# A decoder trunk on eight cores: an S5 loop rebuilt, and all adaLN modulations taken by TensorE in pairs of slots

### Which function is being tuned?

```python
def trunk(x, c, s5_re, s5_im, conv_buf, ffn_buf, p):          # depth 2
    mods = (silu(c) @ p['w_ada'] + p['b_ada']).reshape(n, DEPTH, 2, 3, D_MODEL)   # 12*1024 columns
    for i in range(DEPTH):
        shift, scale, gate = mods[:, i, 0, 0], mods[:, i, 0, 1], mods[:, i, 0, 2]
        h = x * (1 + scale) + shift
        m = s5_mixer(h, ...) if i == 0 else short_conv_mixer(h, ...)
        x = layer_norm(ALPHA * x + gate * m)
        shift, scale, gate = mods[:, i, 1, 0], mods[:, i, 1, 1], mods[:, i, 1, 2]
        f = conv_ffn(x * (1 + scale) + shift, ...)            # up, causal conv of 3, gelu(gate) * val, down
        x = layer_norm(ALPHA * x + gate * f)

def s5_mixer(h, ...):
    u = h @ w_in                                              # 64 groups of 16 channels
    a_bar = exp(lam * dt); b_bar = (a_bar - 1) / lam * b      # complex, 64 states in each group
    states = scan(s[t] = a_bar * s[t-1] + b_bar @ u[t])
    y = gelu(real(c @ states) + d * u)
    z = y @ w_glu
    return z[:D] * sigmoid(z[D:]), states[-1]
```

### What was edited?

- The 5 slots that GpSimd and VectorE summed within FFN 0 are gone; TensorE takes all 32. Six are taken one by one at the start, 14 in pairs in the S5 loop (one pair in each of its first 7 blocks), 12 in the norms, two pairs in each of the first three. A pair takes 6 matmuls of 128 columns for each of 8 row blocks of the weights (L470 had one of 384 columns for each slot), and the sum over the four quadrants is made by two small matmuls instead of three transposes and a reduction.
- In the S5 loop VectorE makes the tables of blocks 2 to 7 (GpSimd those of 0 and 1), gets the earlier state first and starts the scans from it, and leaves four planes of products to TensorE, which sums them in the output matmuls; the block that multiplied C by the state (L1163 to L1169) is gone, and the rotations are wider and fewer instructions. The state inputs are matmuls of 32 rows, four side by side, straight from UW.
- Before the loop VectorE takes 5 of 8 rows of blocks of the earlier tokens' modulation (GpSimd took 3, ScalarE 5, now 3), and the powers' tables are half as large.
- Seven GLU units run their first seven row blocks ahead of the last S5 output; all eight PSUM banks are used for GLU. The GLU slots are loaded in plain order through the ring.
- In the norms the centring, squaring and scaling go in quarters instead of halves; the last norm multiplies by its gain ahead of the variance and writes y to a packed tile.

The diff, cut to its core:

```diff
-ADA_LOOP = (2, 1, 1, 1, 1, 1, 1, 1)
-ADA_TAIL = 2
-ADA_NORM = (4, 4, 2)
-N_POOL = 5
-ADA_S5 = ADA_FIRST + sum(ADA_LOOP) + ADA_TAIL
+ADA_LOOP = (2,) * (KC - 1) + (0,)
+ADA_NORM = (4, 4, 4)
+N_POOL, ADA_POOL = 5, 21
+ADA_S5 = ADA_FIRST + sum(ADA_LOOP)
 SLOT = 3 * D
+N_FIRST_PAIR = ADA_FIRST + sum(ADA_LOOP) // 2
+NORM_BANK = (4, 3, 5)
+TURN = (3, 4, 5, 6) + tuple((S_GLU + n) % NSLOT for n in range(NSLOT))
+DVE_HP = 5
+GLU_FIRST = (0, 1, 4, 5, 6, 2, 3)
+GLU_BANK = (6, 7, 4, 5, 0, 1, 2, 3)
+Y_PLANE = (0, 2, 2, 1)
...
-            power_table(0)
-
-            a = [TAB_A[:, pl, NP_:2 * NP_, WIN // TBN] for pl in range(2)]
-            b = [TAB_B[:, pl, NP_:2 * NP_, WIN % TBN] for pl in range(2)]
-            product([A_WIN[:, pl, :] for pl in range(2)], a, b, [PT[:, i, 0:NP_] for i in range(4)]).then_inc(s_aw, 1)
-            for j in range(1, KC):
-                power_table(j)
-                rotation_table(j)
-
-            pool.wait_ge(s_crs, 1)
-            for u in range(3 * N_POOL):
-                if u % 3 == 0:
-                    pool.wait_ge(*slot_loaded(POOL_AT[u // 3]))
-                if u >= 2:
-                    pool.wait_ge(s_ppu, u - 1)
-                pool.tensor_tensor(WC[u % 2], CROW, bc(slot(POOL_AT[u // 3])[:, D * (u % 3):D * (u % 3 + 1)].unsqueeze(1), [128, 2, D]),
-                                   ALU.mult).then_inc(s_pp, 1)
...
+            def pair(n, ks):
+
+                if ks[0] == 0:
+                    for i in pair_slots(n):
+                        pe.wait_ge(*slot_loaded(ADA_AT[i]))
+                    if n < N_FIRST_PAIR:
+                        pe.wait_ge(s_eva, n)
+                        pe.wait_ge(s_mod, n)
+                    elif n == norm_pairs(1)[0]:
+                        pe.wait_ge(s_conv, FC - 1)
+                for k in ks:
+                    turn = range(6) if k % 2 == 0 else (2, 3, 0, 1, 4, 5)
+                    for u in turn:
+                        q = u if u < 4 else u - 4 + 2 * (k % 2)
+                        w = slot(ADA_AT[pair_slots(n)[u // ADA_U]])
+                        at = ADA_N * k + 128 * (u % ADA_U)
+                        m = mm(pair_bank(n)[32 * q:32 * (q + 1), 128 * (u // 4):128 * (u // 4 + 1)], SCP[:, k, :], w[:, at:at + 128],
+                               start=k == 0 and u < 4, stop=k == KC - 1 or (u >= 4 and k == KC - 2), skip_group_check=True)
+                if ks[-1] == KC - 1:
+                    m.then_inc(s_used, 2)
+
+            def pair_back(n):
+
+                pe.wait_ge(s_eva, n + 1)
+                mm(pair_bank(n)[:, 256:264], EVA[:, n % 2, 0:128], IDN[:, :].rearrange("p (g m) -> p g m", g=4)[:, :, 0:2],
+                   start=True, stop=True, skip_group_check=True)
+                mm(pair_bank(n)[:, 264:268], EVA[:, n % 2, 128:256], SEL2[:, :, :].rearrange("p u m -> p (u m)"),
+                   start=True, stop=True, skip_group_check=True).then_inc(s_at, 1)
 
             pe.wait_ge(s_silu, 2)
...
-            def state_inputs(j, h):
+            def state_inputs(j):
 
                 pe.wait_ge(s_uev, j + 1)
-                if j == 0 and h == 0:
+                if j == 0:
                     pe.wait_ge(s_bbe, 4)
-                if j and h == 0:
+                if j:
                     pe.wait_ge(s_post, j)
-                if h:
-                    pe.wait_ge(s_buev, 2 * j + 1)
+                    pe.wait_ge(s_mod, ADA_FIRST + j)
                 for pl in range(2):
-                    m = mm(BK[4 + pl][:, 0:2 * NT], BBT[:, pl, j, :], UM[:, 2 * h:2 * h + 2, :], start=True, stop=True)
+                    for i in range(4):
+                        rows = slice(32 * i, 32 * (i + 1))
+                        m = mm(bu_bank(i)[:, NT * pl:NT * (pl + 1)], BBT[rows, pl, j, :], UW[rows, j, :], start=True, stop=True,
+                               skip_group_check=True)
                 m.then_inc(s_bu, 1)
 
...
-                        mm(BK[3][32 * q:32 * (q + 1), 0:NT], CD[:, j % 2, pl, q, :], SS[:, j % 2, pl, q, :],
-                           start=pl == 0, stop=False, skip_group_check=True)
-                pe.wait_ge(s_cs, j + 1)
-                for pl in range(2):
-                    for q in range(QP):
-                        m = mm(BK[3][32 * q:32 * (q + 1), 0:WIN], CSD[:, pl, q, :], PF[:, j % 2, pl, q, 1:WIN + 1],
-                               start=False, stop=pl == 1, skip_group_check=True)
+                        m = mm(BK[3][32 * q:32 * (q + 1), 0:NT], CD[:, j % 2, Y_PLANE[i], q, :], YP[:, j % 2, i, q, :],
+                               start=i == 0, stop=i == 3, skip_group_check=True)
                 m.then_inc(s_y, 1)
 
-
-            window_u(0)
-            earlier_u(0, 0)
-            earlier_u(0, 1)
-            ada(ADA_FIRST)
-            b_blocks()
...
+            for j in range(KC):
                 window_u(j)
...
+                if j == 0:
+                    first_earlier_u(0)
+                    b_blocks()
+                else:
+                    earlier_u(j, 0, range(4))
+                if j >= 2:
+                    s5_output(j - 2)
+                state_inputs(j)
+                powers_back(j, 0)
+                if j:
+                    earlier_u(j, 1, range(4, 5))
+                if ADA_LOOP[j]:
+                    pe.wait_ge(s_buev, j + 1)
+                    pair(ADA_FIRST + j, range(KC))
+                powers_back(j, 1)
+                if j:
+                    earlier_u(j, 1, range(5, PB))
+                else:
+                    first_earlier_u(1)
...
                         pe.wait_ge(s_yg, k + 1)
-                    m = mm(BK[6 - 2 * (n % 2) + v][:, 0:NT], slot(S_GLU + i // 3)[:, D * (i % 3) + 128 * k:D * (i % 3) + 128 * (k + 1)],
+                    m = mm(BK[GLU_BANK[i % 8]][:, 0:NT], slot(S_GLU + i // 3)[:, D * (i % 3) + 128 * k:D * (i % 3) + 128 * (k + 1)],
                            Y[:, k, :], start=k == 0, stop=k == KC - 1)
                 return m
 
-            for i in range(2):
-                glu_unit(i, range(KC - 1))
+            for i in GLU_FIRST:
+                glu_unit(i, range(KC - 2))
+            for i in GLU_FIRST:
+                glu_unit(i, range(KC - 2, KC - 1))
             s5_output(KC - 1)
...
 
             def norm(li):
 
                 cols = slice(C0[li], NT)
-                adas = list(norm_adas(li)) if li < 3 else []
+                pairs = list(norm_pairs(li)) if li < 3 else []
                 if li == 0:
+                    pe.wait_ge(s_gm, KC - 2)
+                    pair(pairs[0], range(4))
                     pe.wait_ge(s_gm, KC - 1)
+                if li == 2:
+                    pair(pairs[0], range(4))
                 for k in range(KC):
                     pe.wait_ge(s_res, KC * li + k + 1)
                     m = mm(BK[7][:, cols], ONES[:, :], XA[:, k, cols], start=k == 0, stop=k == KC - 1)
                 m.then_inc(s_mean, 1)
-                for i in adas[:1]:
-                    ada(i)
+                for n in pairs[:1]:
+                    pair(n, range(4, KC))
                 for k in range(KC):
-                    if k % 4 == 0:
-                        pe.wait_ge(s_cent, 2 * li + 2)
-                        pe.wait_ge(s_sq, 2 * li + k // 4 + 1)
-                    m = mm(BK[7][:, 256 + C0[li]:256 + NT], ONES[:, :], Y[:, k, cols], start=k == 0, stop=k == KC - 1)
+                    if k % 2 == 0:
+                        pe.wait_ge(s_sq, 4 * li + k // 2 + 1)
+                    m = mm(BK[6][:, cols], ONES[:, :], Y[:, k, cols], start=k == 0, stop=k == KC - 1)
                 m.then_inc(s_var, 1)
-                for i in adas[1:]:
-                    ada(i)
-                    ada_back(i - 1)
-                if adas:
-                    ada_back(adas[-1])
+                for n in pairs[:1]:
+                    pair_back(n)
...
+                    if c == 0:
+                        pair_back(norm_pairs(li)[-1])
 
...
                     downs(c - 1)
+                if f == 0:
+                    pair(norm_pairs(1)[0], range(4))
                 downs(FC - 1)
 
             norm(0)
...
+            def take_mods(n):
+
+                us = slice(ADA_U * pair_slots(n)[0], ADA_U * (pair_slots(n)[1] + 1))
+                dve.wait_ge(s_at, n + 1)
+                tt(MOD[:, us, :], pair_bank(n)[:, 256:268].rearrange("p (u m) -> p u m", u=2 * ADA_U),
+                   bc(BADA[:, us].unsqueeze(2), [128, 2 * ADA_U, 2]), A).then_inc(s_mod, 1)
+                fence()
+
...
+            def rotated_inputs(j):
+
+                n = j % 2
+                prs = slice(QP * j, QP * (j + 1))
+                dve.wait_ge(s_buev, j + 1)
+                if j < 2:
+                    dve.wait_ge(s_pfp, j + 1)
+                else:
+                    dve.wait_ge(s_y, j - 1)
+                fence()
+                for x in range(2):
+                    tt(VV[:, x], bc(BU[:, x, :, 0:WIN].unsqueeze(1), [128, 2, QP, WIN]), RT[:, n, :, :, 1:WIN + 1], M)
```

(170 more changed lines are left out.)

550 lines of the change are left out of this document (227 added, 323 removed).

### What does the profiler show before the change?

One profiled execution on the slowest core, in us unless ns is written; L12 is line 12 of the kernel. 1 busy time (PEld: TensorE's weight loads), 2 busy tenths in 40 slices (PEclk: granted clock), 3 DMA queues, 4 the chain that ended last, 5 costly groups with the idle time before them and its releaser, 6 DMA issues.

```text
span 721.9 us, 13280 instructions; the slowest of 8 cores (712.2 to 721.9 us)
## 1 busy us (share of the span) xinstructions
PE 637.3 (88%) x5201; PEld 576.9 (80%) x5201; DVE 479.6 (66%) x1117; ACT 173.9 (24%) x528; POOL 243.4 (34%) x254
## 2 busy tenths in 40 slices
PE   2579489999999899899799888899999999999992
PEld 0158469889889687796799888898799989999991
DVE  5679779999999999413878899985423253233242
ACT  1144122322322322104421111122400042222212
POOL 1359745596696581000554554520000000000000
PEclk9958688888889888788688899989999999999996
DMA  8998004033035606898977979879999998988203
GB/s 239 324 324 271 41 0 118 2 116 119 0 118 155 225 15 214 290 311 281 336 237 251 314 254 299 256 266 308 345 340 339 340 352 308 289 305 286 92 15 29
DMA packets 21198, 157.45 MB, mean 218 GB/s; under 512 B 3856, under 2 KB 6672, under 8 KB 9232
## 3 DMA queue, kind: packets, MB, share of 16 engines
q1 hardware_dynamic: 20416, 156.43, 66.5%
q10 hardware_dynamic: 720, 0.17, 0.1%
HBM read 155.76 MB, written 0.84 MB: 217 GB/s over the span
## 4 chain that ended last, share of the span: by engine, by line
PE 45%; DVE 32%; DVEq 12%; DMA 4%; ACT 3%; issue 2%; SPq 0%
PE bank L681 22%; PE bank L690 10%; PE bank L639 5%; DMA RING<-in_wada 4%; DVE SCR L1193 4%; DVE MOD L1312 4%; DVEq L1311 2%; DVE T L1325 2%; PE bank L470 2%; PE bank L665 1%; PE bank L657 1%; DVE SZ L1147 1%; PE bank L528 1%; DVEq L1148 1%; DVEq L1203 1%
## 5 line engine op out<-in xcount | busy, mean ns | idle before, releaser
L528 PEld LDWEIGHTS bank<-WIN_W,BIG 128*128 128x128 f32 x896 | 119.2, 219 | 5.8 <-ACT BIG L768 3.9
L528 PE MATMUL bank<-WIN_W,BIG 128*128 128x128 f32 x896 | 121.3, 304 | 2.7 <-ACT BIG L768 2.7
L681 PE MATMUL bank<-H,BIG 128*128 128x135 f32 (+2 forms) x1008 | 123.2, 282 | 0.0
L681 PEld LDWEIGHTS bank<-H,BIG 128*128 128x128 f32 x1008 | 121.1, 195 | 0.0
L681 PE MATMUL bank<-H,RING 128*128 128x135 f32 (+2 forms) x784 | 97.3, 285 | 1.5 <-ACT H L879 1.5
L681 PEld LDWEIGHTS bank<-H,RING 128*128 128x128 f32 x784 | 95.5, 198 | 1.7 <-issue 1.7
L1324 DVE SCALAR_TENSOR_TENSOR T<-bank,CWF,T 128x133 f32<-128x133 f32 (+1 forms) x88 | 27.1, 349 | 82.9 <-ACT FB L898 82.0
L896 ACT ACTIVATE T<-bank,CWF 128x135 f32<-128x135 f32 (+1 forms) x88 | 40.2, 461 | 96.1 <-PE bank L681 96.0
L690 PE MATMUL bank<-GH,RING 128*128 128x133 f32 (+1 forms) x320 | 46.3, 306 | 14.2 <-DVE GH L1332 14.2
L690 PEld LDWEIGHTS bank<-GH,RING 128*128 128x128 f32 x320 | 43.7, 217 | 15.2 <-DVE GH L1332 15.2
L470 PE MATMUL bank<-RING,SCP 128*32 128x384 f32 x352 | 40.5, 586 | 17.4 <-DMA RING<-in_wada 17.4
(11 more groups left out here) (249 smaller groups left out, 1000.5 us busy)
## 6 DMA issues: line engine op xcount, KB each, us to landing
BIG<-in_wring SPq DMA_DIRECT2D x31, 1536.0 KB, 15.7
RING<-in_wring SPq DMA_DIRECT2D x28, 1536.0 KB, 13.8
RING<-in_wada SPq DMA_DIRECT2D x22, 1536.0 KB, 13.3
BIG<-in_wada SPq DMA_DIRECT2D x5, 1536.0 KB, 13.6
BIG<-in_wadat SPq DMA_DIRECT2D x3, 1536.0 KB, 20.0
WIN_W<-in_win SPq DMA_DIRECT2D x8, 512.0 KB, 5.0
RING<-in_wadat SPq DMA_DIRECT2D x2, 1536.0 KB, 13.5
BIG<-in_xp SPq DMA_DIRECT2D x1, 2048.0 KB, 22.9
```

The lines of the kernel that those rows point to most:

```text
L528: m = mm(BK[6 + part][:, 128 * i:128 * (i + 1)], HP[:, k, 128 * b:128 * (b + 1)], WIN_W[:, j % WBUF, k, :], start=k == 0, stop=k == KC - 1 ...
L681: m = mm(out[:, cols], w[:, 128 * k:128 * (k + 1)], H[:, k, cols], start=k == 0, stop=k == KC - 1, skip_group_check=True)
```

### How long did it take before?

| what | value |
|---|---|
| span of the profiled execution, slowest core | 721.9 us |
| busy share of the span | PE 88%, DVE 66%, POOL 34%, ACT 24% |
| chain that ended last | PE 45%, DVE 32%, DVE's queue 12%, DMA 4% |
| DMA over the span | 157.45 MB, mean 218 GB/s |
| L528, earlier u, PE, 896 matmuls | 121.3 us busy |
| L639, GLU, PE, 256 matmuls | 37.2 us busy |
| L470, modulation slots on PE, 352 matmuls (16 in each slot) | 40.5 us busy |
| L1312, bias of a summed modulation, DVE, 15 times | 41.7 us busy, 2778 ns each |

### Faster or slower?

Run time went down by 13.6%.

The change takes the kernel from 730.37 us (median of four runs, 720.09 to 739.72) to 623.88 us (median of four, 622.94 to 624.11). The ratio is 0.8643, with a 95% interval of 0.8617 to 0.8668. The profiled execution after has a span of 622.0 us against 721.9.

The account below looks back on a forecast made before the run. Three stages mattered: FFN 0, bound by summed modulations, the S5 loop, where TensorE would replace VectorE as limit, and the start. 723 - 34 (FFN 0) - 12 (loop) - 5 (start) - 10 (GLU) - 4 (norms) = 658 us, range 638 to 683.

Parts of the forecast that it names:

- FFN 0: FFN 0 stage: without the summed modulations in VectorE's chain it falls from 159.0 to about 125 us, minus 34 us.
- S5 loop: S5 loop: VectorE, setting 27.3 us a block, falls to 22; TensorE becomes the limit at 24 to 26, minus 12 us.
- The step that failed: S5 loop: TensorE needs about 22 us a block at full clock and 26 at 0.85, so the period is 24 to 26.
- the GLU term: End of the S5 loop: running GLU ahead of the last output fills VectorE's last chain, minus 10 us.
- The row that the forecast read: S5 loop before: TensorE busy 49.1 us in 50 at a granted clock of 0.81, so just behind VectorE.
- Start and norms: Start loses half of the power tables, minus 5 us; norms, without transposes and in quarters, give 4 us net.
- The way to be slower: Modulation pairs: 96 small matmuls don't run side by side, 11 us against 4; 13 pairs cost 91, total about 749 us.

### Why the prediction fell short: the steps, one by one

The forecast was 658 us with a range of 638 to 683; the kernel takes 623.9. The direction and the largest single step were right, and the range was missed by 14 us. The sum was short by 26.7 us in the S5 loop, 7.7 at the end and 4.6 in GLU, and a little long elsewhere.

The main cause of the gain is that GpSimd no longer works beside VectorE in two stages where VectorE held TensorE up. The old kernel with GpSimd's products and VectorE's sums in FFN 0 left out was 28 us faster, and with GpSimd's tables left out of the S5 loop 31 us, of the 98 us that the change gives.

**FFN 0: right.** It was to fall to about 125 us once VectorE no longer summed modulations that GpSimd multiplied; it went from 159.0 to 125.0 us. With the products and sums alone left out of the old kernel, that stage fell to 131.6 us on a core at full clock, 7.5 us of which were waits for weights, and the kernel from 722.4 to 694.3 us. VectorE's addition of two elements takes 0.16 us by itself and took 4.52 beside GpSimd's product; TensorE waited behind it, 17.9 us in all on the slowest core.

**S5 loop: the mechanism right, the size wrong.** VectorE at about 22 us a block and TensorE at 22 us at full clock was the forecast; they are busy for 21.6 and 22.3 us. The step that failed is the next one, that TensorE would run at a granted clock of 0.85 and so set a period of 24 to 26 us: it runs at 1.00 and the period is 22.95 us. The loop gave 38.7 us where 12 were counted. Six periods give 30 of them (167.7 to 138.1 us on the slowest cores): the first of the six was 32.5 us and is 23.3, the others were 27.0 on average. The last block, from its u to its gelu, gives 9 (43.9 to 34.7 us), and the forecast had that wait only in the GLU term. In the old kernel with GpSimd's tables left out that block took 37.8 us, so 6 of the 9 come with a quiet GpSimd. The other 3 come with the rebuilt block, in which VectorE has the earlier state in hand before its scans; no run separates them further. The main cause of the loop's gain is that GpSimd is out of VectorE's way. The old loop with GpSimd's tables left out had a period of 22.9 us, and the new loop with as many GpSimd products put back had one of 29.0 us. The rebuilding of VectorE's work makes this possible in a kernel that needs its tables: VectorE makes them itself and still needs only 21.6 us.

**The clock: why 0.85 was the wrong number to carry over.** The kernel before showed two kinds of low clock in its S5 loop.

```profile
110.00:275.00 165.00, 149.35 (x1356) 130.51 (x1356) 156.57 (x268) 44.13 (x145) 113.86 (x144) 0.89 0.28 103
```

```profile
110.00:275.00 165.00, 159.20 (x1381) 141.02 (x1380) 156.54 (x269) 44.11 (x145) 116.49 (x144) 0.84 0.33 103
```

The first row is core 0, the second core 2. On cores 0 and 1 TensorE waited 13 us for VectorE in this stretch and showed a mean of 0.89 to 0.90. On core 2 it waited 3 us for it, and the clock was 0.81 for 100 us on end. The period was 27.2 us on both, so it was VectorE's. With VectorE loaded by ten more instructions a block in the new kernel, TensorE idled for 5 us, then ran at 0.50, and the mean was 0.89. That part of the loss belongs to the waits and goes away with them, so it may not be charged to a loop from which the waits are removed. The row that the forecast read, 0.81 with TensorE busy for 49.1 of 50 us, was of the other kind, the steady 0.81, and what brings that is not settled. The loop's code alone doesn't: with only the sums of FFN 0 left out, the same loop ran at 1.00, with dips behind TensorE's waits, up to 246 us on every core, and its period was still 27.3 us. It was seen on all eight cores before, on cores 2 and 3 when only the sums were left out (from 246 us on, while cores 0 and 1 of the same die ran FFN 0 at 0.97 to 1.00), and on none in the kernel after, in the old kernel without GpSimd's tables, nor in the new one with GpSimd busy in its loop or with VectorE loaded.

On another chip a kernel that differed from the new one only in the rows of y showed means of 0.84 to 0.89 in FFN 0 and 0.86 to 0.91 in FFN 1 and took 686.75 us against 748.8 before, a ratio of 0.918. Its S5 loop had means of 0.86 to 0.98 in windows of 20 us and periods of 24.0 us (core 1) to 25.4 (core 4), which is what the forecast had. So that the failed step was off by as much as it was is in part the chip's doing: the forecast's 658 us are a ratio of 0.910 to its 723.

The Trainium skill (TensorE: Matmul & The Clock Gate, Part 1, section "Seeing it yourself", the box on the peak-current limiter) states that a peak-current limit takes a whole die to 13/16 of its clock, 0.81, when three or more of its cores run dense matmuls. The traces agree on the level. They don't on the condition: in the kernel after, eight cores ran FFN 0 and FFN 1 with TensorE 99% busy at 1.00. Nor do they on the whole die, by cores 0 to 3 just named. There the measurement decides, for these kernels.

**GLU behind the last output: right, low.** 10 us were counted for the units run ahead; with two ahead instead of seven that stage took 10.6 us more. The other 4 us are the clock, 145 ns an instruction before (33.15 us for 228, at a mean of 0.78) and 117 after (18.53 for 158, at 1.00).

**Start and norms: about right.** 5 us were counted for the start, 4.3 measured; 4 for the norms, 2.9 measured, with the third one 1.4 us longer through its two further slots. No run takes these apart.

**The end: missing.** The stores of y had no term. Their packing gives 5.5 of the 7.7 us that the end lost; the other 2 go with the last norm's quarters and its gain ahead of the variance, which no run takes apart.

**The way to be slower** was that the 96 small matmuls of a pair cost 11 us where 4 were counted. They cost 2.76 us, 29 ns each, against 112 ns for an instruction of the same 128 columns on the whole array (64 of the earlier u in 7.14 us). So they do run side by side on the four quadrants.

### What carries over to other kernels?

Look for a tiny instruction of VectorE with an absurd duration and compare it with the GpSimd instruction beside it: 4.52 us for two elements was a wait, and taking that work away was worth 25 to 27 us in one stage and, with the tables of another, 4 us a block. Don't carry a granted clock over a change, neither the mean of a stage with waits nor a dense row: the old loop's dense row showed 0.81 and the new loop ran at 1.00. Price the stage at both and give a range that holds both. Price the stores at the very end of a kernel by their landing times, as the profile has them; nothing hides them.

### What did the runs show that was not expected?

- A store whose rows in SBUF are pieces of 516 bytes took 7.3 to 8.0 us to land, and 2.3 to 2.6 us as one contiguous piece for each partition, for the same bytes and after the same work.
- After an idle stretch of some 5 us TensorE worked 5 us at 0.50 before it was back at 1.00.
- The steady granted clock of 0.81, between the two levels, differs between chips, executions and cores: the same FFN code, dense on eight cores, ran at 1.00 in one place (5.5 us a pair of up and down blocks) and at 0.81 on another chip (6.6 us), and the same S5 loop showed it from 100 us in one execution and from 246 us, on two cores alone, in another.
- Two S5 loops that differ in nearly every instruction had the same period, 22.9 us, as TensorE was the limit in both at 1.00, though the new one takes twice the modulation slots.
